# A counted loop on the four idle cores, and five small transfers behind every sixth weight chunk

## What was changed

The odd cores' SyncE turns a counted loop of 2600 turns with one no-op in each. On the even cores, behind every sixth chunk (32 times), SyncE issues five more transfers on the queue of the weights: two float32 values a row from the gains in HBM, into 1, 2, 4, 8 and 15 partitions of a tile that nothing reads. Each counts on a semaphore of its own, for which SyncE waits only at the end.

```diff
@@ -72,6 +72,10 @@
 RING = 13
+PIECES = (1, 2, 4, 8, 15)
+EVERY = 6
+PIECE_AT = list(range(EVERY - 1, CHUNKS, EVERY))
+IDLE_TURNS = 2600
@@ -110,6 +114,7 @@
         unused, e = place("unused", [P, 1], e)
+        piece, e = place("piece", [16, len(PIECES), len(PIECE_AT), 2], e)
@@ -181,6 +186,7 @@
         side_step, folded = sem("side_step"), sem("folded")
+        piece_in = [sem(f"piece_in{k}") for k in PIECES]
@@ -316,11 +322,19 @@
                         sp.dma_start(ring[:, c % RING], weights[WIDE.index(c)]).then_inc(landed[c % RING], 16)
+                    if c in PIECE_AT:
+                        for i, k in enumerate(PIECES):
+                            sp.dma_start(piece[0:k, i, PIECE_AT.index(c)], gains[0:k, 0, 0:2]).then_inc(piece_in[i], 16)
                 for g in OWNS:
                     sp.wait_ge(y_ready, g + 1)
                     sp.dma_start(y_q[:, g], y_sb[:, g]).then_inc(y_stored, 16)
+                for i in range(len(PIECES)):
+                    sp.wait_ge(piece_in[i], 16 * len(PIECE_AT))
                 sp.wait_ge(stored, 16 * 4)
                 sp.wait_ge(y_stored, 16 * 3)
+            with sp.If(sp.partition_id() % STEP == 1):
+                with sp.Fori(0, IDLE_TURNS):
+                    sp.nop()
```

## The program it belongs to

```python
xn = rms_norm(hp, norm_pre_mix[l])
q, k, v, gb, gc, hc = split_proj(xn @ w_in[l])
a = swa_prompt(q, k, v, attn_sinks[l], bias_band, mask_band)   # window 128
u = gc * hc
c = gb * causal_conv(u_ext, conv_w[l], L)                      # three taps
mix = jnp.concatenate([a, c], axis=-1) @ w_out[l]
hp = hp + rms_norm(mix, norm_post_mix[l])
hp = hp + rms_norm(swiglu(rms_norm(hp, norm_pre_ffn[l]), w_gate[l], w_up[l], w_down[l]),
                   norm_post_ffn[l])                           # inner width 5632
# the sample tokens go through the same weights, with a cache of keys and values
```

## Where the time went without the edit

| what | value |
|---|---|
| three timed runs | 583.57, 570.85, 583.32 us |
| the profiled execution's own time | 565.87 us |
| its span, on core 6 | 564.0 us |
| TensorE busy on core 6 | 504.5 us (89%) |
| VectorE busy | 326.5 us (58%) |
| ScalarE, GpSimd busy | 48.9 us, 15.0 us |
| HBM read on core 6 | 197.27 MB |
| a 1024 KB chunk from issue to landing, median | 25.8 us on core 6, 15.5 us on core 0 |

### Profiler output for the unedited kernel

One profiled execution on the slowest core, in us unless ns is written; L12 is line 12 of the kernel. 1 busy time (PEld: TensorE's weight loads), 2 busy tenths in 40 slices (PEclk: granted clock), 3 DMA queues, 4 the chain that ended last, 5 costly groups with the idle time before them and its releaser, 6 DMA issues.

```text
span 564.0 us, 11530 instructions; the slowest of 8 cores (6.7 to 564.0 us)
## 1 busy us (share of the span) xinstructions
PE 504.5 (89%) x5343; PEld 186.9 (33%) x5343; DVE 326.5 (58%) x230; ACT 48.9 (9%) x125; POOL 15.0 (3%) x27
## 2 busy tenths in 40 slices
PE   4599999999999699999997889999999987576995
PEld 3263356656433223233332222344333221111221
DVE  1030004311195449899696469796977996445963
ACT  3210013300100320100010100011002000000001
POOL 4001300000000000000000000000000000000000
PEclk9799999999999889999999999999999998887998
DMA  7999999899999949999999999999999999948601
GB/s 294 413 421 364 364 423 413 309 338 320 354 378 424 376 159 397 421 418 413 417 421 413 373 362 334 355 410 416 418 422 419 420 422 410 359 159 275 257 28 60
DMA packets 29616, 199.52 MB, mean 354 GB/s; under 512 B 3515, under 2 KB 3725, under 8 KB 8960
## 3 DMA queue, kind: packets, MB, share of 16 engines
q1 hardware_dynamic: 28368, 195.57, 88.1%
q0 software_dynamic: 1056, 2.96, 1.5%
q10 hardware_dynamic: 144, 0.25, 0.1%
HBM read 197.27 MB, written 1.50 MB: 352 GB/s over the span
## 4 chain that ended last, share of the span: by engine, by line
PE 53%; DMA 37%; DVE 5%; issue 2%; ACT 1%; SPq 1%; DVEq 0%
PE ps L594 43%; DMA ring<-in_weights 37%; PE ps L589 5%; DVE side L813 4%; PE ps L554 2%; PE ps L501 2%; DVE hp L911 0%; DVE hpg L914 0%; PE ps L689 0%; PE ps L673 0%; PE ps L678 0%; PE ps L652 0%; SPq L274 0%; DVE y_sb L936 0%; DVE zg L785 0%
## 5 line engine op out<-in xcount | busy, mean ns | idle before, releaser
L594 PE MATMUL ps<-ring,xf 128*32 128x512 f32 (+1 forms) x1968 | 201.5, 564 | 10.6 <-DMA ring<-in_weights 9.1
L813 DVE SCALAR_TENSOR_TENSOR side<-ring,xf,side 128x2048 f32<-128x2048 f32 (+1 forms) x72 | 152.4, 2169 | 14.5 <-DMA ring<-in_weights 12.3
L594 PE MATMUL ps<-ring,h_op 128*32 128x512 f32 x896 | 109.7, 639 | 23.0 <-DMA ring<-in_weights 23.0
L594 PEld LDWEIGHTS ps<-ring,xf 128*32 128x32 f32 x1968 | 62.3, 111 | 146.2 <-issue 116.4
L813 DVE SCALAR_TENSOR_TENSOR side<-ring,h_op,side 128x2048 f32<-128x2048 f32 x38 | 87.7, 2348 | 34.3 <-DMA ring<-in_weights 34.3
L594 PE MATMUL ps<-ring,xt 128*32 128x256 f32 x1536 | 89.5, 389 | 6.1 <-DMA ring<-in_weights 6.1
L594 PEld LDWEIGHTS ps<-ring,xt 128*32 128x32 f32 x1536 | 49.6, 113 | 41.8 <-DMA ring<-in_weights 7.1
L594 PEld LDWEIGHTS ps<-ring,h_op 128*32 128x32 f32 x896 | 28.3, 115 | 103.1 <-issue 52.0
L594 PE MATMUL ps<-ring,mix 128*32 128x512 f32 x344 | 37.5, 593 | 0.0
L589 PE MATMUL ps<-ring,xt 128*32 128x512 f32 x224 | 27.8, 594 | 0.0
L843 DVE COPY kd<-kv_sb 128x4 f32<-128x4 f32 x1 | 0.2, 174 | 36.2 <-ACT kv_sb L433 36.2
(11 more groups left out here) (135 smaller groups left out, 155.1 us busy)
## 6 DMA issues: line engine op xcount, KB each, us to landing
ring<-in_weights SPq DMA_DIRECT2D x160, 1024.0 KB, 25.8
ring<-in_narrow SPq DMA_DIRECT2D x32, 768.0 KB, 20.5
x_q<-in_x_in SPq DMA_DIRECT2D x1, 1024.0 KB, 13.4
x_q<-in_x_in SPq DMA_DIRECT2D x1, 768.0 KB, 5.2
gain<-in_gains POOLq DMA_DIRECT2D x1, 768.0 KB, 14.2
bias<-bias_rows POOLq DMA_DIRECT2D x2, 384.0 KB, 9.5
out_y_q<-y_sb SPq DMA_DIRECT2D x3, 256.0 KB, 2.1
kc<-in_cache_k POOLq DMA_DIRECT2D x1, 256.0 KB, 7.2
```

The lines of the kernel that those rows point to most:

```text
L594: mm = nc.tensor.matmul(acc(s_, g)[GN * j:GN * j + GN], operand(s_, g, k), ring[:, c % RING, at:at + n], start=opens, stop=k == last, skip ...
L813: mm = nc.vector.scalar_tensor_tensor(out=side[:, t, 0:n], in0=w, scalar=x_t, in1=side[:, t, 0:n], op0=ALU.mult, op1=ALU.add)
```

## Measured

New time over old: 1.158, so slower.

The kernel with the change takes 665.99 us (median of 4 runs, 665.36 to 666.6) against 581.25 us before (570.85 to 583.57): slower by 16%, ratio 1.158 with a 95% interval of 1.144 to 1.173. Some executions of a kernel are disturbed and take longer, so the ratios here compare undisturbed runs, while the medians take in all. It is not the working cores that are slower. This is the list of cores after the change, each with its span and granted TensorE clock; the earlier trace rows has three of them before.

A forecast was written before the change was run, and what follows sets the result against it. It took core 6, held by TensorE (53%) and late weights (37%), to set the end. 37% of the small transfers' 20 us, 7 us, on the faster run's 571 us gave 578 us; it predicted 577 us, range 545 to 597.

The forecast's parts named there:

- the one on the loop: Odd cores: end after 6.8 us before; stay off the end if a turn takes under 0.21 us; likely but not safe.
- a dear turn: Odd cores' loop: a costly turn, or most pieces on the lagging engine, gives over 590 us; slower by over 2%: 0.32.
- The step on the small transfers: Weights' queue: 0.063 us a packet, 0.63 us per group on one engine, 20 us over 32 groups, 7 us at the end.
- The reading that core 6 loses 40 us: Core 6, 494 to 508 us: few DMA engines lag, others lack free slots; some 40 us lost against core 0.
- The loop touches no worker: Odd cores' loop: claimed to leave the working even cores unaffected; no time of its own in the sum.
- a way to a faster kernel: Lagging DMA engines: graded load or awake odd cores keep them in step, 535 to 545 us; faster by over 2%: 0.33.

## Afterwards

### Why the prediction was wrong

The forecast was 577 us (its sum came to 578), between 545 and 597; measured were 666 us. The step that failed is the one on the loop: that an odd core "stays off the end as long as a turn takes less than" 0.21 us, which was held "likely but not safe". A turn takes more, 0.251 us, shown by the loop's length: with 2600 turns the odd cores end at 663.6 us on average, with 1900 turns at 488.1 us. The loop alone, without the small transfers, takes 665.8 us. That is the whole cause of the slower kernel: four cores that compute nothing outlast the four that do by 140 us. With 700 turns fewer the same change takes 525.2 us, 8% less than before. The limit of 0.21 us follows from the slowest worker's 564 us; as the workers came to end at 524 us, it was really 0.20 us, and a turn is beyond both. No row priced a turn, so the loop's end should have been a range of its own: at 0.1 us a turn it is 267 us, at 0.3 us 787 us, and the slowest worker's 564 us lies between. The prediction spoke of a dear turn only as "over 590 us" and left its time outside of the range.

The Trainium skill, "Advanced Engine Details and Errata", section "Control Flow Timing", gives about 108 ns for a compare-and-branch. No run here times a branch alone; a turn of this loop, with the no-op and the count, took 251 ns, more than twice that.

- The step on the small transfers, by which their packets add 20 us to one DMA engine and seven microseconds to the end: mis-sized. A small packet was taken at 0.063 us, from a queue of packets of 1.7 KB on average. The trace after the change has 960 packets of 8 bytes on the weights' queue of core 6 that took 8.65 us together, 0.009 us each, a seventh; a completion of 4 bytes took 0.009 us as well. Ten of these on one engine behind each sixth chunk, as the prediction has it, are 0.09 us and not 0.63, at most 2.9 us in the whole run. With loops of 1900 or 2600 turns on the odd cores, the even cores average 522.2 and 522.8 us with the small transfers and 522.3 us without (2600 turns). SyncE's 1.6 us for issuing five of them delayed no worker that these times show, as forecast. That the 1,920 added packets are 32 times 30 for data and as many for completions agrees with the Trainium skill, "DMA: Bandwidth & Descriptors", section "Why a DMA increments its semaphore by 16 and not by 1", by which a transfer issued so uses, and gets completions from, only the largest number of engines up to 16 that divides its rows.
- The reading that core 6 loses 40 us because a few of its 16 DMA engines lag: right in kind. On that core it is one at a time. Before, the last of a chunk's 16 arrivals came up to 35 us behind the 15th on core 6, and never over 3 us behind it on core 0.
- "The loop touches no worker": wrong. The prediction itself named a way to a faster kernel, that odd cores which stay awake keep the lagging engines in step, and that holds: with the loop alone all four even cores end at 521 to 523 us. Its other half, that the graded small transfers do it, does not: with those alone the even cores end at 521 to 585 us and the kernel takes 584 us (571 to 587), as before. The forecast for a faster kernel, 535 to 545 us, was also too high: the kernel with 1900 turns takes 525 us.
- What an odd core does for its worker is local to the two neighbours. With loops on cores 3 and 7 only, cores 2 and 6 end at 521 to 524 us in every run, while core 0 needs 564 to 567 and core 4 540 to 543. With loops on cores 5 and 7 only, cores 4 and 6 end at 521 to 524 us and cores 0 and 2 take 565 to 588 us. And it lasts about as long as the neighbour runs: with loops of 1000 turns, which end at 262 us, the first arrival over 5 us late comes at 334 us.

What stays open is why a neighbour that has ended makes a DMA engine lag. It isn't enough by itself: core 0 of the kernel before ended at 523.8 us beside a core that had ended at 6.8 us, and with loops of 1000 turns core 6 was spared in all ten runs. A core that loops moves nothing: 7 packets and 0.07 MB in its whole run, so it doesn't help by traffic of its own. The records of an ended core stop with it, so what its end sets off isn't seen. The Trainium skill, "Trainium Kernel Development and Optimization", section "NeuronCore Architecture", gives 24 GiB of HBM to each pair of cores; the reach of the effect agrees with a pair that shares something, and no run here shows whether it is that. Whether any other long-lived instruction on the odd core would do what the loop does wasn't tried. Nor was the loop of 1900 turns on all odd cores without the small transfers; that it gives 525 us too is inferred from the even cores of the loop alone.

### What to carry to other kernels

Give every counted loop a price per turn before it is put on a core, and compare its end with the end of the slowest core: an idle core counts in the time as much as a working one. When equal cores take unequal times, compare the 15th and 16th arrival of their transfers before anything is added to the queue; one late engine looks in the averages like a lack of bandwidth. If a program leaves every second core idle, how long those cores live is a thing to measure.

### What the runs showed of the hardware

- A turn of a counted loop with one no-op took 0.251 us on SyncE.
- An even core whose odd neighbour ran for 486 us or more ended at 520.7 to 524.3 us, in every run of five kernels. An even core whose neighbour ended at 6 to 20 us ended anywhere from 520 to 588 us.
- The harm begins late: in the profiled runs, the first arrival more than 5 us late came 67 us or more after the neighbour's end, at 334 us or later where that was at 262 us, and at 80 us or later where it was at 7 to 19 us.
- An 8-byte packet among 8 KB packets took 9 ns of an engine, and 160 small transfers on the weights' queue cost the even cores half a microsecond or less (522.2 and 522.8 us with them, 522.3 us without).
